# Sums of squares of the attention heads: channels folded in half before the product with ones

**Profiler page.** How to read it: one execution, slowest core, us unless ns; L and a number is a source line. 1 busy time by engine, 2 the same in 40 slices (tenths; PEclk the granted TensorE clock), 3 DMA queues, 4 the chain that set the end, 5 groups by cost and what they waited for, 6 DMA issues and landing times. The chain is left out here.

```text
span 2280.4 us, 31343 instructions
## 1 busy us (share of the span) xinstructions
PE 2235.5 (98%) x11056; PEld 1872.0 (82%) x11056; DVE 1397.9 (61%) x2594; ACT 1232.1 (54%) x2509; POOL 399.2 (18%) x672
## 2 busy tenths in 40 slices
PE   7989999999999999999999999999999999999999
PEld 5778888888888888778788888888888888888887
DVE  5857667585867675586755728366382754828451
ACT  5646666566666665555545455454545545455440
POOL 1335161524435160560000000000000000000000
PEclk9999999999999999999999999999999999999999
DMA  4222232313222245586111121121211211121241
GB/s 137 54 51 61 60 70 75 80 39 82 49 68 61 59 102 179 188 257 211 52 42 45 40 57 47 38 56 30 65 38 38 66 40 46 38 58 55 91 171 63
DMA packets 301726, 174.26 MB, mean 76 GB/s; under 512 B 97228, under 2 KB 284004, under 8 KB 301572
## 3 DMA queue, kind: packets, MB, share of 16 engines
q1 hardware_dynamic: 301572, 172.26, 26.5%
HBM read 143.66 MB, written 28.56 MB: 76 GB/s over the span
## 5 line engine op out<-in xcount | busy, mean ns | idle before, releaser
L390 PE MATMUL b_front<-g_h_hi,wa_w_hi 128*128 128x512 f32 x2064 | 823.9, 399 | 5.3 <-PEq L1557 3.0
L390 PE MATMUL b_front<-g_h_lo,wa_w_hi 128*128 128x512 f32 x2064 | 828.6, 401 | 0.0
L390 PE MATMUL b_front<-g_h_hi,wa_w_lo 128*128 128x512 f32 x2064 | 824.9, 400 | 0.0
L390 PEld LDWEIGHTS b_front<-g_h_hi,wa_w_hi 128*128 128x128 f32 x2064 | 389.5, 189 | 82.4 <-issue 6.1
L390 PEld LDWEIGHTS b_front<-g_h_lo,wa_w_hi 128*128 128x128 f32 x2064 | 389.7, 189 | 77.0 <-issue 0.2
L390 PEld LDWEIGHTS b_front<-g_h_hi,wa_w_lo 128*128 128x128 f32 x2064 | 389.2, 189 | 76.4 <-issue 0.5
L2209 ACT ACTIVATE b_acc<-b_front,g_gains 128x512 f32<-128x512 f32 x96 | 66.2, 689 | 301.7 <-DVE p_qk L2528 200.9
L1281 DVE SCALAR_TENSOR_TENSOR a_acc<-a_x_raw,a_hw,a_acc 128x512 f32<-128x512 f32 x192 | 157.0, 818 | 6.6
L2399 DVE TENSOR_TENSOR wa_w_lo<-wa_raw,wa_w_hi 128x1024 fp32r<-128x1024 f32 x79 | 95.6, 1210 | 106.0 <-ACT wa_w_hi L2155 106.0
L773 POOL TENSOR_TENSOR a_bt<-a_bd,a_bx 128x112 f32<-128x112 f32 (+29 forms) x248 | 117.5, 474 | 213.6 <-DMA a_bd<-u_tiles 194.8
L776 POOL TENSOR_TENSOR a_bx<-a_bx,a_bt 128x112 f32<-128x112 f32 (+29 forms) x248 | 131.3, 529 | 19.4
(11 more groups left out here) (355 smaller groups left out, 4076.5 us busy)
## 6 DMA issues: line engine op xcount, KB each, us to landing
wa_raw<-in_b_w_in_dram SPq DMA_DIRECT2D x80, 512.0 KB, 3.9
wa_raw<-in_a_w_in_dram SPq DMA_DIRECT2D x48, 512.0 KB, 4.5
p_w_raw<-in_a_w_out_dram SPq DMA_DIRECT2D x40, 512.0 KB, 4.1
a_out<-a_og SPq DMA_DIRECT2D x64, 128.0 KB, 1.9
a_zx<-inverse_tiles SPq DMA_DIRECT2D x16, 384.0 KB, 4.4
p_a_raw<-a_out SPq DMA_DIRECT2D x40, 128.0 KB, 5.2
u_tiles<-a_u SPq DMA_DIRECT2D x8, 512.0 KB, 3.2
a_bd<-u_tiles SPq DMA_DIRECT2D x32, 128.0 KB, 3.6
```

The costliest lines, as they stand in the source:

```text
L390: last = pe.matmul(out, w[:, k, :], a[:, k, ks], start=(n == 0), stop=(n == 23))
```

**Old kernel.**

- time, median of 3 runs: 2280.46 us (2274.29 to 2285.18)
- span of the profiled execution: 2280.4 us
- PE busy: 2235.5 us (98%)
- DVE busy: 1397.9 us (61%)
- ACT busy: 1232.1 us (54%)
- granted TensorE clock, 1200 to 2180 us: 1.00 of full speed
- PE busy from 1200 to 2180 us: in every microsecond
- remainder of the squares, L2493: 96 times, 690 ns each

**Reference program.**

```python
def rms_norm(x, g):
    xf = x.astype(jnp.float32)
    y = xf * lax.rsqrt(jnp.mean(xf * xf, axis=-1, keepdims=True) + EPS)
    return (y * g.astype(jnp.float32)).astype(x.dtype)

def dilated_attention_mixer(h, positions, w_in, q_norm_g, k_norm_g, w_out):
    ...
    q, k, v = qkv[:, :, 0], qkv[:, :, 1], qkv[:, :, 2]
    q = rms_norm(q, q_norm_g[:, None, :])
    k = rms_norm(k, k_norm_g[:, None, :])
    ...
    q, k = partial_rope(q, cos, sin), partial_rope(k, cos, sin)
```

**Patch.** The squares of channels 0 to 63 and of channels 64 to 127 now go into two tiles of 64 partitions and are added there by VectorE. The 64 sums are rounded into the lower 64 partitions of one tile, `sq_rows`, and the remainder goes into its upper 64, so one product with ones sums all. The rounding moves on ScalarE from delay 3 to delay 4, and VectorE forms the remainder behind the shuffle and the sine product instead of ahead of them. The semaphore `carrier`, which nothing waits for, becomes one for both layers.

```diff
 # ScalarE
                     for head, q in qk_at(m, n, s, 3):
...
                         act.activation(acc[:, half], proj[half][:, :], ACT.Copy,
                                        scale=r.gains[:, gain:gain + 1]).then_inc(rope, 1)
-                        act.activation(sg[:, half], proj[half][:, :], ACT.Square).then_inc(evac, 1)
-                        act.wait_ge(evac, head * B_HALVES + (q + 1))
+                        act.wait_ge(sq_low, head * 12 + q)
+                        act.activation(sg[low_rows, half], proj[half][low_rows, :], ACT.Square)
+                        act.activation(sq_up[low_rows, :], proj[half][up_rows, :], ACT.Square).then_inc(evac, 1)
+                    for head, q in qk_at(m, n, s, 4):
+                        act.wait_ge(sq_sum, head * 12 + (q + 1))
                         act.wait_ge(nsum, head * 12 + (q + 1))
-                        act.activation(sq_hi[:, :], sg[:, half], ACT.Copy).then_inc(sq_high, 1)
+                        act.activation(sq_rows[low_rows, :], sq_up[low_rows, :], ACT.Copy).then_inc(sq_high, 1)
 # TensorE
-                        pe.matmul(side[:, :], r.ones_r[:, :], sq_hi[:, :], start=True, stop=False)
-                        pe.matmul(side[:, :], r.ones_r[:, :], sq_lo[:, :], start=False, stop=True).then_inc(nsum, 1)
+                        pe.matmul(side[:, :], r.ones_r[:, :], sq_rows[:, :], start=True, stop=True).then_inc(nsum, 1)
 # VectorE
                     for head, q in qk_at(m, n, s, 4):
-                        dve.wait_ge(sq_high, head * 12 + (q + 1))
-                        dve.tensor_tensor(sq_lo[:, :], sg[:, q % 2], sq_hi[:, :].bitcast(F32),
-                                          ALU.subtract).then_inc(sq_low, 1)
+                        dve.wait_ge(evac, head * B_HALVES + (q + 1))
+                        dve.tensor_tensor(sq_up[low_rows, :], sq_up[low_rows, :], sg[low_rows, q % 2],
+                                          ALU.add).then_inc(sq_sum, 1)
...
                         dve.stream_shuffle(swap[:, :], x, [(i + HR) % ROPE for i in range(ROPE)]).then_inc(ropes, 1)
                         dve.wait_ge(ropes, head * 48 + (4 * q + 1))
                         dve.tensor_tensor(swap[:, :], swap[:, :], rope_tables.sin[:, cols], ALU.mult).then_inc(ropes, 1)
+                        dve.wait_ge(sq_high, head * 12 + (q + 1))
+                        dve.tensor_tensor(sq_rows[up_rows, :], sq_up[low_rows, :], sq_rows[low_rows, :].bitcast(F32),
+                                          ALU.subtract).then_inc(sq_low, 1)
                         dve.tensor_tensor(x, x, rope_tables.cos[:, cols], ALU.mult).then_inc(ropes, 1)
```

More of the change, by code:

```diff
@@ L430, in rows, with delta_heads @@
         return self.o_turned[k0 * P:k1 * P, cols].rearrange("(k p) n -> p k n", p=P)
-def delta_heads(nc, g, weights, proj, o_turned, front, o_stored, early):
+def delta_heads(nc, g, weights, proj, o_turned, front, o_stored, early, carrier):
     with ExitStack() as ctx:
@@ L537, in delta_heads @@
         totals = sem("totals")
-        carrier = sem("carrier")
         block = ctx.enter_context(nc.Block())
@@ L1883, in take, with attention_heads @@
         act.activation(self.cos[:, :], self.cos[:, :], ACT.Sin)
-def attention_heads(nc, r, rope_tables, weights, front, o_turned, final):
+def attention_heads(nc, r, rope_tables, weights, front, o_turned, final, carrier):
     with ExitStack() as ctx:
@@ L1901, in attention_heads @@
         sg = m_.sb("sg", [P, 2, HALF])
-        sq_hi = m_.sb("sq_hi", [P, HALF], F32R)
-        sq_lo = m_.sb("sq_lo", [P, HALF], F32R)
+        sq_rows = m_.sb("sq_rows", [P, HALF], F32R)
+        sq_up = m_.sb("sq_up", [P, HALF])
+        low_rows, up_rows = slice(0, P // 2), slice(P // 2, P)
         swap = m_.sb("swap", [ROPE, HALF])
@@ L1948, in attention_heads @@
         o_stored = final.o_stored
-        carrier = sem("carrier")
+        sq_sum = sem("sq_sum")
         block = ctx.enter_context(nc.Block())
@@ L2580, in program @@
             o_stored = banks.sem("o_stored")
+            carrier = banks.sem("carrier")
             early = EarlyProjection(g, weights, a_w_out[0], a_out)
-            delta_heads(nc, g, weights, proj, a_out, front, o_stored, early)
+            delta_heads(nc, g, weights, proj, a_out, front, o_stored, early, carrier)
             rope_tables = RopeTables(nc, layer, g, positions)
@@ L2587, in program @@
             final = FinalProjection(nc, layer, g, weights, front, b_w_out[0], b_out, x1, out[0])
-            attention_heads(nc, g, rope_tables, weights, front, b_out, final)
+            attention_heads(nc, g, rope_tables, weights, front, b_out, final, carrier)
             final.run(g)
```

**Estimate beforehand.** TensorE was taken to bound the attention layer; 22 us saved on products against 41 us of new waits in some 7 heads gave a 19 us loss, 2299 us, range 2268 to 2320.

**After the run.** New time over old: 1.0189, so slower.

The changed kernel takes 2322.78 us (median of 4 runs, 2319.42 to 2326.85) against 2278.47 us for the kernel before (median of 4): a ratio of 1.0189, 95% interval 1.0173 to 1.0205. The forecast was 2299 us, 2268 to 2320: right in its direction, but the time lies above the range and the loss of 44 us is more than twice the 19 us forecast.

A forecast was written before the change was run, and what follows sets the result against it.

The forecast's parts named there:

- the turn: ScalarE-VectorE loop, copy through last product of a half: about 6.3 us before, 6.9 to 7.0 us after the change.
- TensorE's half: TensorE's time per half in the attention layer: 5.93 us before, 5.70 us after the change.
- Price of the saved product: One product fewer on TensorE for each of 96 halves, worth 0.23 us each: 22 us saved, not 37.
- The mechanism: Attention layer: the ScalarE-VectorE loop, already slower than TensorE's half, lengthens, so TensorE waits mid-head, 5.9 us a head.
- 0.05 us of slack: Kernel before, eighth half: VectorE's remainder ends just 0.05 us ahead of its product on TensorE.
- the sum: Waits of 5.9 us a head in some 7 heads: 41 us lost, against 22 us saved.
- the list: TensorE's waits per head: 2.0 us at the fifth half, 0.8 sixth, 1.2 each seventh and eighth, 0.7 twelfth.
- the first head should lose less: First head, lacking the previous head's output work on VectorE, loses less; some 7 heads carry the 41 us.
- the remainder's later place: VectorE's remainder moves behind the addition, shuffle and sine product, ending about 2 us later within its group.

**Why the prediction was wrong in size and right in direction.**

The main cause of the 44 us lost (2278.47 to 2322.78) is the turn of the loop between ScalarE and VectorE. ScalarE may copy a projected half only when VectorE has used up the half two before, and VectorE's group of steps for that half starts with ScalarE's results. The change put an addition of 0.62 us at the head of the group and made two of its steps start 0.20 us later together, so the turn went from 6.35 to 7.10 us, while the product it saved brought TensorE's half down from 5.89 to 5.67 us. With all of the work kept and only VectorE's last product drawn ahead of two rotary steps, the turn was 5.79 us and the time 2283.7 us: 39 us of the loss came back.

- **Price of the saved product: right.** It was put at its pitch, the 0.23 us from its start to the next matmul's, and not at its duration of 0.39 us: 22 us in 96. The kernel before with the second product left out and all else as it was took 2267.6 instead of 2280.6 us; the 13 us gained and the 8.5 us that its trace gained in waits make 21.5. TensorE's half was put a little high, at 5.93 and 5.70 us; it was 5.89 and is 5.67.
- **The mechanism: right.** The forecast was a loop slower than TensorE's half, which makes TensorE wait for VectorE's remainder in the middle of each head. Already before, it waited 0.4 us at the eighth half, where the forecast read 0.05 us of slack. In two heads of eight it now waits by 2.6, 1.1, 1.6 and 1.6 us at the fifth to eighth half and 1.2 at the twelfth, by the idle times in its trace; forecast were 2.0, 0.8, 1.2, 1.2 and 0.7. In five others a stretch of TensorE at half its clock behind the first of these waits, 1.6 us longer than at full clock, takes the place of the second and of part of the third, and such a head takes as long, 142.6 to 142.7 us. The forecast had no such stretch.
- **Wrong: the waits were sized too small.** The step that failed is the sum, some 7 heads with 5.9 us each, 41 us. The head's period grew by 5.2 us, and with the 12 x 0.23 = 2.7 us saved in it that is 7.9 us of waits a head. In 8 heads it makes 63 us, and 63 - 22 = 41 us is the span's growth of 39.4 within 2 us: the attention layer of that execution started 2.1 us earlier than before. The medians differ by 44 us, those of the larger set of runs of the kernel before, 2280.57 us, by 42. Three things are in the 22 us of waits that were missing. The turn was put at 6.9 to 7.0 us and is 7.10: the sum left out the 0.09 us from VectorE's last product to the next copy and the 0.20 us of the two later steps, and had the stretch ahead of VectorE's group 0.1 too long. In the two heads whose waits stand where the list has them, each came out 0.2 to 0.5 us longer, once the 0.15 us by which an idle time overstates the loss is taken off. The wait at the first score matmul of the third group, 0.77 us, was not in the list: it comes from the last product of the twelfth half, at the end of the same chain. The third is the first head, with 8 us.
- **Wrong: "the first head should lose less".** It was put at no loss in the sum. It has no output work on VectorE, but also no score or value matmuls on TensorE between its early halves, which are 5.7 and 6.1 us apart there and 8.4 in the other heads, so the turn holds TensorE from its third half on. Seven waits for the remainder, from 0.46 to 1.56 us, and the 0.81 us at the score matmuls stand in its trace: as much as in the other heads.
- **Right in size, half wrong in price: the remainder's later place.** Forecast was that it ends 2 us later in its group, which costs slack; it ends 2.1 us later (1543.79 + 0.69 - 1541.72 = 2.76 us behind the group's start, before 0.69). By itself the place costs nothing: the kernel before with only the remainder moved behind the shuffle and the sine product took 2278.2 us against 2280.6, since the shuffle then starts behind the copy alone and the turn is 5.35 us. In the changed kernel the addition took the remainder's place at the head of the group, and that gain was lost. The wait at the fifth half, 2.6 us, is the one that a shorter turn left as it was; with the addition left out it was 1.8 us, and how much of that the place alone accounts for no run shows.
- **The addition's own share** was measured at 21 us: with it left out the time was 2302.0 us. The turn was still 6.81 us, because the shuffle at the head of the group then waited for both squares and started 0.18 us later behind the copy than the addition had, and the remainder waited 0.20 us for the rounding, which ScalarE does behind the root of the half before. So the other half of the loss is in the change even without the addition.

A VectorE step on 64 partitions costs as much as one on 128: the addition took 681 ns, the remainder on 128 partitions before took 690 ns, and the sine product on 32 took 679 ns. The Trainium skill, page "VectorE: DVE Perf Modes", section "Why `tensor_reduce` can't reduce along partition axis", says that the engine streams along the free dimension with one independent lane per partition, and these three times agree. Folding channels over the partitions therefore adds an operation to VectorE and takes none away.

**What to carry to other kernels.**

Where two engines hand a few buffers back and forth, work out the turn from the trace, from one copy's start to the next, and compare it with the pace of the engine that bounds the kernel; busy shares of 55 to 65% say nothing of it. An operation taken off the bounding engine is worth only what the turn leaves (13 of 22 us here), and one put at the head of the other engine's group is paid in every turn that bounds, less the waits that it covers. Ahead of any such trade, look for two cheaper steps: draw forward what frees the buffers (39 us here), and open the group with what needs the least, which took the turn from 6.35 to 5.35 us, though by itself hardly any time off a kernel that TensorE bounds. No run here joins the second with one product instead of two, so what the two would give together is not shown.

**What the runs showed of the hardware that I had not expected.**

TensorE's clock followed its waits within a head. Behind an idle time of 2.6 us its granted clock fell to 0.50 of full speed for some 3.4 us in five of seven heads of the changed kernel, and in five of seven with VectorE's last product drawn forward. In the first case the waits that followed shrank by as much; in the second there was little to shrink, and each such head took 1.2 us longer.

VectorE's remainder that reads partitions 0 to 63 and writes 64 to 127 starts 0.71 us behind the 0.68 us sine product, and the cosine product, back on partition 0, again 0.71 us behind the remainder. Where the remainder read and wrote all 128 partitions, in the same place behind the sine product, it followed at 0.61 us, and so did the cosine product: successive operations there overlap by 0.07 us, and these don't. It isn't the 64 partitions: the shuffle follows the addition, on the lower 64, at 0.62 us. The two steps are 0.2 us of the turn. The Trainium skill, page "VectorE: DVE Perf Modes", section "Two Vector instructions with no wait between them", has a model by which an instruction whose output starts in another quadrant (32 partitions) than the last one's output waits until every earlier instruction has finished; these rows agree with it.
